# Gathers of five products instead of six, with results and inner rows waited for by piece

### What does this kernel compute?

```python
def moe(h, router, wg, wu, wd):
    logits = (h @ router).astype(jnp.float32)
    top_v, top_i = lax.top_k(logits, TOP_K)
    gates = jax.nn.softmax(top_v, axis=-1)
    combine = jnp.sum(jax.nn.one_hot(top_i, N_EXPERTS, dtype=jnp.float32) * gates[..., None], axis=-2)
    y = jnp.zeros_like(h)
    for e in range(N_EXPERTS):
        y = y + combine[..., e:e + 1].astype(h.dtype) * swiglu(h, wg[e], wu[e], wd[e])
    return y
...
    return rmsnorm(x, norm_final), jnp.stack(S_out), jnp.stack(buf_out)
```

### Which lines change?

Tokens lie in tiles of 128, 128 and 8 rows. The last tile holds the rounded parts of its 8 tokens in rows 0 to 7 and their rests in rows 32 to 39, with zeros between, so that one product over 40 rows covers both, and a gather has five products. Its slots and marks are written twice accordingly. The rounded results of an expert are waited for one by one by VectorE, with the pieces in another order; the hidden values are turned as their columns are finished, and in the last expert the first four transposes stand ahead of a part of the scatter. The scatter of the last mark tile waits for the rests by piece. The final norm keeps thirds of 88 tokens.

```diff
@@ -22,10 +22,13 @@
...
 SEG = 128
-ROWS = T // 3
+ROWS = 128
+TWICE = 40
+THIRD = T // 3
+THIRDS = tuple((THIRD * i, THIRD) for i in range(3))
+PARTS = 4 * N_EXPERTS
 MARK_TILES = N_EXPERTS * CAP // 128
-TOKEN_TILES = ((0, ROWS), (ROWS, ROWS), (2 * ROWS, ROWS))
-LAST_PROMPT = SEQ - 2 * ROWS
+TOKEN_TILES = ((0, ROWS), (ROWS, ROWS), (2 * ROWS, T - 2 * ROWS))
 LEVELS = (1, 2, 4, 8, 16, 32, 64)
@@ -317,12 +320,12 @@
...
             spare = 32 * quadrant(e, 3)
-            for b, c0, width, spares in ((6, 0, 2 * DOWN_PART, (0, 1)), (7, 2 * DOWN_PART, DOWN_PART, (2,))):
+            for b, c0, width in ((6, 0, 2 * DOWN_PART), (7, 2 * DOWN_PART, DOWN_PART)):
                 for g, lane, rows in runs:
                     yield (3 * e + g) // 4, slice(lane, lane + rows), c0, b, slice(lane, lane + rows), 0, width
-                for g in spares:
-                    lane = 32 * quadrant(e, g)
-                    yield (3 * e + g) // 4, slice(lane, lane + 32), 3 * DOWN_PART, b, slice(spare, spare + 32), DOWN_PART * (g % 2), DOWN_PART
+            for g in range(3):
+                lane = 32 * quadrant(e, g)
+                yield (3 * e + g) // 4, slice(lane, lane + 32), 3 * DOWN_PART, 6 + g // 2, slice(spare, spare + 32), DOWN_PART * (g % 2), DOWN_PART
@@ -657,6 +660,8 @@
...
                 act.wait_ge(h_turned, n + 1)
+                if n == 2:
+                    act.wait_ge(plain_rounded, 3)
                 act.activation(h_hi[0:rows, i, 512 * c:512 * (c + 1)], bank[H_BANKS[n]][0:rows, :], ACT.Copy).then_inc(h_hi_done, 1)
@@ -830,6 +835,7 @@
...
                     if L and (it, s) == (1, 3):
+                        act.activation(h_hi[0:32, 2, :], consts[0:32, 0:D_MODEL], ACT.Copy, scale=0.0).then_inc(plain_rounded, 1)
                         round_tokens(0)
@@ -901,8 +907,9 @@
...
                 act.wait_ge(hot_turned, m + 1)
-                turned = bank[MARK_BANKS[m]][:, 0:3 * (ROWS + 4 * N_EXPERTS)].rearrange("p (i c) -> p i c", i=3)[:, :, 0:ROWS]
-                act.activation(slot_hot[:, m, :].rearrange("p (i t) -> p i t", i=3), turned, ACT.Copy).then_inc(hot_copied, 1)
+                turned = bank[MARK_BANKS[m]][:, 0:3 * (PARTS + ROWS)].rearrange("p (i c) -> p i c", i=3)[:, :, PARTS:]
+                act.activation(slot_hot[:, m, 0:2 * ROWS].rearrange("p (i t) -> p i t", i=2), turned[:, 0:2, :], ACT.Copy)
+                act.activation(slot_hot[:, m, 2 * ROWS:T], turned[:, 2, 0:T - 2 * ROWS], ACT.Copy).then_inc(hot_copied, 1)
@@ -1244,6 +1252,10 @@
...
                 dve.wait_ge(h_hi_done, n + 1)
+                if i == 2:
+                    dve.tensor_tensor(h_hi[32:32 + rows, i, 512 * c:512 * (c + 1)], bank[H_BANKS[n]][0:rows, :],
+                                      h_hi[0:rows, i, 512 * c:512 * (c + 1)].bitcast(f32), ALU.subtract).then_inc(h_lo_done, 1)
+                    return
                 dve.tensor_tensor(h_lo[0:rows, i, 512 * c:512 * (c + 1)], bank[H_BANKS[n]][0:rows, :],
@@ -1277,12 +1289,18 @@
...
             dve.wait_ge(route, CHOSEN)
-            step_of(dve.scalar_tensor_tensor(slot[tok, :, :].rearrange("p i e -> p (i e)"), bank[7][tok, 32:32 + 3 * N_EXPERTS], 1.0,
-                                             chosen[tok, :, :].rearrange("p i e -> p (i e)").bitcast(f32), ALU.add, ALU.mult))
+            last_tile = slice(0, T - 2 * ROWS)
+            for i, of, to in ((2, last_tile, last_tile), (2, last_tile, slice(32, TWICE)), (slice(0, 2), tok, tok)):
+                width = N_EXPERTS if i == 2 else 2 * N_EXPERTS
+                at_col = 32 + 2 * N_EXPERTS if i == 2 else 32
+                flat = lambda t: t if i == 2 else t.rearrange("p i e -> p (i e)")
+                last_slot = dve.scalar_tensor_tensor(flat(slot[to, i, :]), bank[7][of, at_col:at_col + width], 1.0,
+                                                     flat(chosen[of, i, :]).bitcast(f32), ALU.add, ALU.mult)
+            step_of(last_slot)

...

-                for i, (_, rows) in enumerate(TOKEN_TILES):
+                for i, rows in enumerate((ROWS, ROWS, TWICE)):
                     shape = [rows, e1 - e0, CAP]
@@ -1340,15 +1358,15 @@
...
                 for i, (tile, lanes, c0, b, rows, of, width) in enumerate(down_parts(e)):
-                    if i == 0 or b == 7:
-                        dve.wait_ge(y_hi_done, DOWN_DONE[e] + sum(1 for part in down_parts(e) if part[3] == 6) if b == 6 else DOWN_DONE[e + 1])
+                    same_quadrant = 1 if i == DOWN_DONE[e + 1] - DOWN_DONE[e] - 3 else 0
+                    dve.wait_ge(y_hi_done, DOWN_DONE[e] + i + 1 + same_quadrant)
                     hi, lo = (packed[lanes, tile, half, c0:c0 + width] for half in range(2))
...

-                parts = bank[MARK_BANKS[m]][lane:lane + rows, 0:3 * (ROWS + 4 * N_EXPERTS)].rearrange("p (i c) -> p c i", i=3)
-                return parts[:, ROWS + 4 * e:ROWS + 4 * (e + 1), :]
+                parts = bank[MARK_BANKS[m]][lane:lane + rows, 0:3 * (PARTS + ROWS)].rearrange("p (i c) -> p c i", i=3)
+                return parts[:, 4 * e:4 * (e + 1), :]
@@ -1754,26 +1772,26 @@
...
                 pe.wait_ge(h_lo_done, 3 if kt < KT // 2 else 6)
-                for m in range(6):
+                for m in range(5):
                     i, part = m // 2, (h_hi, h_lo)[m % 2]
...
                         pe.wait_ge(hot, i + 1)
-                    rows = TOKEN_TILES[i][1]
+                    rows = (ROWS, ROWS, TWICE)[i]
                     mm = pe.matmul(bank[gather_bank(n)][:, 0:4 * CAP], part[0:rows, i, 128 * kt:128 * (kt + 1)],
-                                   token_hot[0:rows, i, 4 * q:4 * q + 4, :].rearrange("p e s -> p (e s)"), start=(m == 0), stop=(m == 5))
+                                   token_hot[0:rows, i, 4 * q:4 * q + 4, :].rearrange("p e s -> p (e s)"), start=(m == 0), stop=(m == 4))
                 mm.then_inc(gathered, 1)
...
                     pe.wait_ge(route, HALVED)
-                    pe.wait_ge(plain_rounded, 3)
+                    pe.wait_ge(plain_rounded, 4)
                 if m == MARK_TILES - 1:
                     pe.wait_ge(packed_done, 2 * KT - 2)
-                width = ROWS + 4 * N_EXPERTS
-                for i in range(3):
-                    mm = pe.matmul(bank[MARK_BANKS[m]][:, width * i:width * (i + 1)], token_hot[0:ROWS, i, :, :].rearrange("p e s -> p (e s)")[:, 128 * m:128 * (m + 1)],
-                                   turner[0:ROWS, i, :], start=True, stop=True)
+                for i, (_, rows) in enumerate(TOKEN_TILES):
+                    first = (PARTS + ROWS) * i
+                    mm = pe.matmul(bank[MARK_BANKS[m]][:, first:first + PARTS + rows], token_hot[0:rows, i, :, :].rearrange("p e s -> p (e s)")[:, 128 * m:128 * (m + 1)],
+                                   turner[0:rows, i, 0:PARTS + rows], start=True, stop=True)
                 mm.then_inc(hot_turned, 1)
@@ -1791,14 +1809,14 @@
...

-            def turn_hidden(e):
-
-                for p, (c0, width) in enumerate(PIECES):
-                    pe.wait_ge(act_done, 6 * e + 6)
+            def turn_hidden(e, pieces=(0, 1, 2)):
+
+                for p in pieces:
+                    c0, width = PIECES[p]
+                    pe.wait_ge(act_done, 6 * e + (3, 5, 6)[p])
                     for k in range(width // 128):
...
                     mm.then_inc(hid_turned, 1)
-
@@ -1846,24 +1864,27 @@
...
             pe.wait_ge(y_lo_done, DOWN_DONE[last])
-            for kt in range(3):
-                if kt == 2:
-                    turn_hidden(last)
-                for m in range(MARK_TILES - 1):
-                    scatter(m, kt)
+            def scatter_first(kts):
+
+                for kt in kts:
+                    for m in range(MARK_TILES - 1):
+                        scatter(m, kt)
+            scatter_first((0, 1))
+            turn_hidden(last, (0,))
+            scatter_first((2,))
+            turn_hidden(last, (1, 2))
             for j in range(FE):
...
                 unit_e("down", j, HEAD_UNITS + TURN_UNITS * last + j, last)
-            for kt in range(3, 6):
-                for m in range(MARK_TILES - 1):
-                    scatter(m, kt)
+            scatter_first((3, 4, 5))
+            for kt in range(6):
+                if kt % 4 == 0:
+                    pe.wait_ge(y_lo_done, DOWN_DONE[last] + (2, 4)[kt // 4])
+                scatter(MARK_TILES - 1, kt).then_inc(scattered, 1)
             pe.wait_ge(y_lo_done, DOWN_DONE[N_EXPERTS])
-            for kt in range(6):
-                scatter(MARK_TILES - 1, kt).then_inc(scattered, 1)
             for kt in range(6, KT):
-                for m in range(MARK_TILES - 1):
-                    scatter(m, kt)
+                scatter_first((kt,))
                 scatter(MARK_TILES - 1, kt).then_inc(scattered, 1)
```

More of the change, by code:

```diff
@@ L212, in build_program @@
         scaled_m = at("scaled_m", [128, KT, T], 71552)
-        h_lo = at("h_lo", [128, 3, D_MODEL], 105344, f32r)
+        h_lo = at("h_lo", [128, 2, D_MODEL], 105344, f32r)
```

(15 more changed lines are left out.)

### Where does the old version spend its time?

How to read it: one execution, slowest core, us unless ns; L and a number is a source line. 1 busy time by engine, 2 the same in 40 slices (tenths; PEclk the granted TensorE clock), 3 DMA queues, 4 the chain that set the end, 5 groups by cost and what they waited for, 6 DMA issues and landing times.

```text
span 824.2 us, 21510 instructions
## 1 busy us (share of the span) xinstructions
PE 811.7 (98%) x9335; PEld 619.5 (75%) x9335; DVE 396.8 (48%) x673; ACT 339.9 (41%) x555; POOL 167.3 (20%) x146
## 2 busy tenths in 40 slices
PE   9999999999999999999999999999999999999995
PEld 7999899999999999988997445454545454545565
DVE  6999677777765546898673011111120302030216
ACT  6857766444453438658864121120302011212113
POOL 4330186565420212421640000000000000000001
PEclk9999999999999999999999999999999999999996
DMA  7943267555587644533596999999999999999601
GB/s 293 358 158 101 72 217 283 183 172 183 191 333 261 216 144 151 166 128 117 195 364 257 414 353 419 385 407 389 406 398 388 415 377 414 378 415 369 268 2 54
DMA packets 52430, 222.47 MB, mean 270 GB/s; under 512 B 6208, under 2 KB 6336, under 8 KB 51694
## 3 DMA queue, kind: packets, MB, share of 16 engines
q1 hardware_dynamic: 50670, 209.61, 68.0%
q0 software_dynamic: 960, 9.50, 2.9%
q10 hardware_dynamic: 720, 2.18, 0.7%
HBM read 214.25 MB, written 7.47 MB: 269 GB/s over the span
## 4 chain that ended last, share of the span: by engine, by line
PE 91%; DVE 5%; ACT 2%; issue 1%; DVEq 0%; ACTq 0%
PE bank L1790 42%; PE bank L1471 12%; PE bank L1472 12%; PE bank L1473 12%; PE bank L1633 2%; PE bank L1762 2%; PE bank L1435 2%; DVE sb_w_lo L994 1%; PE bank L1500 1%; DVE at_sided L1135 1%; PE bank L1844 1%; PE bank L1799 1%; PE bank L1467 1%; ACT sb_w_hi L598 1%; PE bank L1489 1%
## 5 line engine op out<-in xcount | busy, mean ns | idle before, releaser
L994 DVE TENSOR_TENSOR sb_w_lo<-sb_raw,sb_w_hi 128x1024 fp32r<-128x1024 f32 (+1 forms) x114 | 171.0, 1501 | 57.2 <-ACT sb_w_hi L598 55.7
L1471 PE MATMUL bank<-at_act_hi,sb_w_hi 128*128 128x264 f32 x656 | 188.4, 287 | 0.0
L1472 PE MATMUL bank<-at_act_lo,sb_w_hi 128*128 128x264 f32 x656 | 185.8, 283 | 0.0
L1473 PE MATMUL bank<-at_act_hi,sb_w_lo 128*128 128x264 f32 x656 | 185.8, 283 | 0.0
L598 ACT ACTIVATE sb_w_hi<-sb_raw 128x1024 fp32r<-128x1024 f32 (+1 forms) x114 | 125.1, 1103 | 98.0 <-PE bank L1473 94.3
L1790 PE MATMUL bank<-at_ring,at_rows_x 128*32 128x352 f32 x2160 | 163.0, 459 | 0.0
L1790 PEld LDWEIGHTS bank<-at_ring,at_rows_x 128*32 128x32 f32 x2160 | 69.7, 110 | 87.5 <-issue 85.9
L1346 DVE SCALAR_TENSOR_TENSOR at_packed<-bank,sb_slot_gate,at_packed 32x256 fp32r<-32x256 f32 (+5 forms) x52 | 28.8, 554 | 218.0 <-ACT at_packed L898 216.6
L1471 PEld LDWEIGHTS bank<-at_act_hi,sb_w_hi 128*128 128x128 f32 x656 | 123.6, 188 | 0.4 <-DVE sb_w_lo L994 0.3
L1472 PEld LDWEIGHTS bank<-at_act_lo,sb_w_hi 128*128 128x128 f32 x656 | 123.7, 189 | 0.1
L1473 PEld LDWEIGHTS bank<-at_act_hi,sb_w_lo 128*128 128x128 f32 x656 | 123.0, 187 | 0.0
(11 more groups left out here) (271 smaller groups left out, 1150.1 us busy)
## 6 DMA issues: line engine op xcount, KB each, us to landing
at_ring<-in_moe_w_down_dram SPq DMA_DIRECT2D x66, 512.0 KB, 8.4
at_ring<-in_moe_w_gate_dram SPq DMA_DIRECT2D x46, 704.0 KB, 9.9
at_ring<-in_moe_w_up_dram SPq DMA_DIRECT2D x44, 704.0 KB, 6.5
sb_raw<-in_up_units_dram SPq DMA_DIRECT2D x44, 512.0 KB, 3.3
sb_raw<-in_in_units_dram SPq DMA_DIRECT2D x39, 512.0 KB, 4.2
at_weights<-in_moe_w_up_dram SPq DMA_DIRECT2D x20, 704.0 KB, 6.2
at_weights<-in_moe_w_gate_dram SPq DMA_DIRECT2D x18, 704.0 KB, 10.2
sb_raw<-in_down_units_dram SPq DMA_DIRECT2D x16, 704.0 KB, 4.1
```

The costliest lines, as they stand in the source:

```text
L994: dve.tensor_tensor(w_lo[s][:, 0:kts, :], raw[s][:, 0:kts, :], w_hi[s][:, 0:kts, :].bitcast(f32), ALU.subtract).then_inc(lo_done, 1)
L1471: pe.matmul(out[:, 0:T], w_hi[s][:, k, :], hi[:, c, :], start=(c == 0), stop=False)
L1472: pe.matmul(out[:, 0:T], w_hi[s][:, k, :], lo[:, c, :], start=False, stop=False)
L1473: mm = pe.matmul(out[:, 0:T], w_lo[s][:, k, :], hi[:, c, :], start=False, stop=(c == halves * kts - 1))
```

### How long did it take before?

| | |
|---|---|
| time, median of 3 runs (lowest to highest) | 825.27 us (825.11 to 825.86) |
| the profiled execution, its own time and span | 826.16 us, 824.2 us |
| TensorE (PE) busy | 811.7 us, 98% |
| VectorE (DVE) busy | 396.8 us, 48% |
| ScalarE (ACT) busy | 339.9 us, 41% |
| gathers, first product | 425.6 us |
| experts, first product | 445.98 us |
| last expert's down products | 787.55 to 802.0 us |
| granted TensorE clock, whole span | 0.992 |

### Did it help?

Change in run time: +0.39%.

The changed kernel took 828.22 us (median of 20 runs, 827.10 to 833.41) against 825.94 us for the kernel before (20 runs, 824.92 to 828.14): ratio 1.0039, 95% interval 1.0027 to 1.0052. It is slower, by about 2.3 us, where 6.8 us less were forecast. The profiled execution shown here took 827.69 us, with a span of 825.8 us, 1.6 us longer than the span of 824.2 us before; what follows splits that 1.6 us.

What follows compares the result with a forecast made beforehand. TensorE was taken to set the time where the change acts. Gathers 2.6 us (after 0.2 us given back), last expert's wait 1.1 us and the end 3.1 us sum to 6.8 us less: 818.5 us, range 816.8 to 820.8 us.

Steps and rivals of the forecast that it cites:

- Sixteen fewer products give 2.8 us: Gathers: at 0.176 us a product, whatever its rows of tokens, sixteen fewer products save 2.8 us.
- VectorE's extra slot operations give back 0.2 us: Ahead of the marks: two more small slot operations, which TensorE must nearly wait for, cost 0.2 us.
- The weight stream moves with TensorE: Experts: TensorE releases the stream's requests, so it moves earlier with it and the 2.6 us are kept.
- Turning the first hidden piece of the last expert early covers a wait of 1.15 us: Last expert: an early first turn, with ten scatter products behind it, covers TensorE's wait before the transposes; 1.1 us gained.
- The end gives 3.1 us, with VectorE as the limit: Last scatter and after: waits by piece gain about 3.0 us, limited by VectorE's own queue, plus 0.1 us in closing sums.
- the lower-clock case: Last scatter: even at a granted clock of 0.59, TensorE's 36 products end 2.7 us earlier; no chance given.
- The strongest way to a slower end: Weight stream swallows the gathers' 2.8 us; ScalarE and VectorE slow each other in one bank: near 827 us, no separate chance.

Runs made afterwards that it cites:

- the run with the order changed: The changed kernel with every second gather taking its 40-row product first instead of last: 826.34 us, ratio 1.0009 to the kernel before.

### Why was the prediction wrong?

The forecast was 818.5 us, 6.8 us less than before; the changed kernel took 828.22 us, 2.3 us more. The main cause is the row counts of neighbouring products. The last tile of the changed kernel makes TensorE alternate between products over 128 rows and one over 40 (in the gathers) or 8 (in the turning of the marks), and at each such passage the queue of weight loads stands still, for 0.24 us going in and 0.18 us coming out, waiting for nothing that the profile names. A gather of five products takes 1.27 us so, where five steps of 0.176 us would be 0.88 us: 0.2 us lost a passage. We call it a drain, as if TensorE finished what is under way before it loads the next weights; the traces show the standing still and its price, not what goes on inside. With the fifth product of each gather over 128 rows, mostly zeros, the kernel took 821.93 us instead of 828.22 us; with 72 rows 821.88 us; with 64 rows, and nothing else changed, 829.44 us.

- *Sixteen fewer products give 2.8 us, as a product costs by its 384 moving columns and not by its rows.* This is the step that failed. Within one kind the rows indeed do not count: 128-row products follow each other in 0.176 us, as those of 88 rows did. But 16 gathers had 32 passages of about 0.2 us, which the sum put at nothing, and the gathers went from 16.92 us to 19.73 us, 2.8 us more instead of 2.8 us less. Padded to 128 rows, 30 of the products take 5.44 us, 0.18 us each. The Trainium skill, "TensorE: Matmul & The Clock Gate", Step-by-step, says of the weight load that its time goes with the columns and that the row count does not matter; the traces agree on the load itself (0.18 us over 40 rows, 0.19 us over 128) and not on when it can begin: where kinds alternate it starts late, and there the measurement decides.
- *The products that turn the marks were not in the sum.* They should have been: the third product of each three went from 88 rows to 8 and drains too. The two groups grew from 1.90 us to 3.57 us. With these over 128 rows as well the kernel took 820.60 us, 1.3 us less than with the gathers alone.
- *VectorE's extra slot operations give back 0.2 us.* Too small by 0.5 us. TensorE waits 0.3 us for them; then the three short products that follow this wait take 0.58 us, where the same three took 0.23 us before in one piece with what stood ahead of them, and the way to the first gather is 0.7 us longer in all. No drain is in that: it is as long where the gathers are padded to 128 rows. A further 0.6 us ahead of it was there also in a run that had only the end changed, and the first of the four products ahead of the first gathers starts anywhere between 422.4 us and 423.7 us in the timelines of the eight traces, so it is put down to the run and not to the change.
- *The weight stream moves with TensorE.* Right. From the first expert product to the last expert's down products it is 340.21 us whether the experts start at 452.24 us or, with the padded product, at 446.41 us.
- *Turning the first hidden piece of the last expert early covers a wait of 1.15 us.* Right: the wait is gone, and the experts' stretch is 1.4 us shorter, as the transposes themselves take 0.9 us instead of 1.1 us.
- *The end gives 3.1 us, with VectorE as the limit.* Right: from the last expert's first down product to the end of the span it is 3.2 us less, and VectorE works without a gap from its first rest to the additions. The granted clock held at 1.00 in the scatter, so the lower-clock case did not come. This end and the early turning alone, on the old tiles of 88 rows, took the kernel from 826.01 us to 822.72 us, with 4.6 us less in the traces from the experts on.

The strongest way to a slower end was named wrongly as well: it was a weight stream that swallows the gathers' gain, and ScalarE and VectorE slowing each other in one bank. The stretch of the experts is as long for either start, and ScalarE's seven results took 3.85 us (3.84 us before) and VectorE's seven rests 4.17 us (4.09 us). Without drains, with the gathers and the turning padded to 128 rows, the change is worth 820.60 us, 5.4 us faster than before where 6.8 us were forecast. The trace of that run accounts for most of the missing 1.4 us: 0.5 us by which the way to the first gather was underrated, 0.3 us of a wait of TensorE for a copy of ScalarE, which the shorter gathers bring into the path, and 0.6 us of a later start ahead of it all.

### What carries over to other kernels?

Before products are saved by packing a small remainder into a tile of its own, look at the row counts of the neighbours: a product over 64 rows or fewer between products over more than 64 costs two drains, here about 0.2 us each, together more than twice the 0.176 us of the product that was saved. Pad the short one with zeros to over 64 rows (here 72 and 128 rows took the same time, 821.88 us and 821.93 us), or put short ones side by side, which saved 1.9 us. In a trace, look at the step from one weight load to the next and not at TensorE's busy time, which stayed at 98 to 99% while this was lost.

### What did the runs show of the hardware?

- The drain is invisible in the page's busy shares: TensorE counts as busy for 25.00 of 25.00 us from 430 to 455 us in both kernels, and only the load queue shows idle time, put down to "issue" (6.1 us in 27 places ahead of the gathers' loads, none before). The mark alone proves nothing: up to 455 us the loads of the experts have it too, in the kernel before in 30 places with 5.0 us.
- A passage costs a load its overlap: the 40-row load starts 0.43 us behind the load ahead of it and the next 0.36 us behind that, where 0.176 us is the step between loads of 128 rows.
- Whether 8 and 40 rows are of one kind stays open. In the one place where a load of 40 rows follows one of 8 (in the run with the order changed) it starts 0.21 us behind it, as a load of 128 rows does in the changed kernel.
- The kernels with the 40-row or 64-row product also scatter more. Six of the 20 runs of the changed kernel took 831 to 833 us, at a mean granted clock of 0.988 to 0.994, the others 827 to 830 us at 0.994 to 0.997; over 64 rows five of ten took 830 to 834 us at 0.988 to 0.992. The four experiments without the drain in the gathers stayed within 1.5 us in four or five runs each, but the kernel before, without it too, spread over 3.2 us in 20 runs, the changed kernel over 6.3 us. No profile shows such a run, so it is not shown where in it the clock falls, nor that the drains make it fall. With those six left out the changed kernel's median would be 827.87 us instead of 828.22 us, which is a part of why the medians lie 2.3 us apart and the profiled spans 1.6 us.
